# Taking the products of a zero matrix out of a two-block transformer kernel on one core

## The chip, the core and the metric

The kernel runs on one NeuronCore of a Trainium2 chip. The core has TensorE (matrix products, PE in the profile; its weight loads are PEld), VectorE (DVE), ScalarE (ACT), GpSimd (POOL) and SyncE (SP), which run their own instruction streams and meet at semaphores. [...] The metric is the device time of one execution in microseconds, as a median of several runs; less is better.

## What is computed

A token array x of 256 x 1024 goes through two different two-layer transformer blocks, in float32.

```python
def first_block(x, ...):
    for l in range(2):
        x = layer_norm(ALPHA * x + 0.5 * swiglu(x, ffn1...), ln1)
        y = hybrid_mixer(x, w_in[l], ...)          # pooling heads | sparse attention heads, then @ w_out
        x = layer_norm(ALPHA * x + y, ln2)
        x = layer_norm(ALPHA * x + 0.5 * swiglu(x, ffn2...), ln3)

def second_block(x, ctx, ...):                     # 256 latent tokens and 256 context tokens
    for l in range(2):
        h = rms_norm(x) * (1 + sc1) + sh1          # the context alike
        y = even_mixer(h, ...) if l == 0 else odd_mixer(h, ...)   # GQA + HGRN2 | neighbourhood attention
        x = x + g1 * rms_norm(y)
        x = x + g2 * rms_norm(conv_ffn(rms_norm(x) * (1 + sc2) + sh2))
```

Each FFN has 2816 hidden units; the second block's also has a width-3 convolution over tokens. The result is x after both blocks.

## The kernel before

The program is a chain of phases, one for each FFN, mixer part, output projection or norm. Each phase is a block of five instruction streams written by hand, with semaphores inside it and a barrier of all engines at its end (line 207 in the profile). Nothing is reordered: the order in the code is the order on each engine.

Activations lie as [feature, token] tiles of 128 features (`x_T`); weights stream from HBM in 512 KB tiles through two or three buffers. Every large product is made in three passes of rounded float32: ScalarE makes the high part of an operand (`gu_hi`, `x_hi`, `dn_hi`, `h_hi`), VectorE the low part (`gu_lo` and so on), and TensorE multiplies high by high, high by low and low by high. In an FFN phase a loop over 22 hidden tiles does gate and up products of a tile (lines 813 to 831) and the down products of the tile before (line 842), which accumulate in PSUM over all tiles.

At the end of an FFN of the first block the whole sum stands in PSUM as [token, feature], two token tiles of two banks. VectorE and ScalarE normalise it into `z` (`ln_vector`, `ln_scalar`), and TensorE turns `z` back with 16 transposes (`turn_tensor`, line 307), eight for each token tile as soon as that tile is normalised. ScalarE and VectorE apply gain and bias while they copy the result to `x_T`, and the barrier follows. The output projection of the first block's mixers (`out_phase`) ends in the same way; there the first token tile is complete earlier than the second. The token norm before the last FFN (`out_token_phase`) normalises and turns tile by tile (`turn_z`, line 1531).

The second block's norms sum squares over features, which is over partitions, so TensorE does it by products with ones: in `prenorm_phase` (lines 2347 and 2349), and in the norm at the head of the FFN over both streams (`ffn_both_phase`: `norm.sums`, line 521, then `norm.spread`, line 529, which spreads the root over partitions). The first products of that FFN (line 1189) need the normalised tiles (`both_x_hi`) and the first two weight tiles' high parts (`gu_hi`, line 1264).

`idle_products(pe, k, bank, n)` issues n products of a 128x128 zero tile with a moving operand of 512 zero columns into a PSUM bank that nobody reads at the time. A product in plain float32 is two MATMUL instructions in the trace, so n products are 2n instructions of line 315. The calls stand

- at the start, 7 products before `begin.turn_x`, which waits for x's rows (line 635);
- in every FFN phase with a layer norm and in `out_phase`, 2 products before the transposes and 1 behind them;
- in `ffn_both_phase`, 3 before `norm.sums`, 4 behind `norm.spread`, 4 before the down products of the last tile (line 1211);
- in `out_token_phase`, 1 before, 3 between and 1 behind the two groups of transposes;
- in `prenorm_phase`, 11 at its end (4 where it also makes the bias tables of the odd mixer, by the products of line 2264);
- at the end of `odd_attend`, 2.

They stand in TensorE's stream like other products: an instruction behind them starts when they are done and its own semaphores allow it.

Of the kernel before, what the change touches and what calls it, by code (L numbers as in the profile page):

```python
# [41 lines left out]
P = 128  # L42
# [8 lines left out]
BANK = 512  # L51
# [249 lines left out]
def turn_tensor(pe, k, s, z, sem, st=0, bank=4):  # L301

    for tt in range(TT):
        for f in range(FT):
            if f % 4 == 0:
                pe.wait_ge(s["z0_ready" if f == 0 else "z1_ready"], st * TT + tt + 1)
            last = pe.transpose(turned(k, f, bank)[:, tt * P:(tt + 1) * P], z[:, tt, f * P:(f + 1) * P], k.ident[:, :])
            if tt == TT - 1 and f % 2:
                last.then_inc(sem, 1)


def idle_products(pe, k, bank, n):

    for _ in range(n):
        pe.matmul(k.ps[:, bank, :], k.zero[:, :], k.zero[:, :].unsqueeze(1).broadcast_to([P, BANK // P, P]), start=True, stop=True, skip_group_check=True)


def ln_buffers(nc, ctx):
# [373 lines left out]
def ffn_phase(nc, k, w_gate, w_up, w_down, src, ln=None, conv=None, post=None, mod=None, loaded=None, ahead=(), reloads=False, begin=None, early=None, final=None):  # L692
# [23 lines left out]
    with ExitStack() as ctx:  # L716
# [24 lines left out]
        with phase(nc, names) as (block, s):  # L741
# [64 lines left out]
            def _(pe):  # L806
# [72 lines left out]
                        begin.turn_rest(pe, s, fixed)  # L879

                if begin:
                    pe.wait_ge(s["zeroed"], 1)
                    idle_products(pe, k, 0, 7)
                    begin.turn_x(pe, s)
                if ln:
                    for tt in range(TT):
# [7 lines left out]
                    final.turn(pe, s)  # L894
                down(LAST, LAST % 2, end=True)
                if not final:
                    idle_products(pe, k, 7, 2 if ln else 1)
                    turn_tensor(pe, k, s, t_ln.z, s["ln_turned"] if ln else s["po_turned"])
                    idle_products(pe, k, 0, 1)

            @block.scalar
            def _(act):
# [179 lines left out]
def ffn_both_phase(nc, k, b, w_gate, w_up, w_down, conv, gains, loaded, ahead, l):  # L1082
# [23 lines left out]
    with ExitStack() as ctx:  # L1106
# [19 lines left out]
        with phase(nc, names) as (block, s):  # L1126
# [11 lines left out]
            def tiles(eng, step):  # L1138
                for t in range(4):
                    step(t, t % 2, t)  # L1140
                with eng.Fori(0, PAIRS) as j:
                    for n in range(2):
                        step(j * 2 + (4 + n), n, None)
                for t in range(NF - 4, NF):
                    step(t, t % 2, t)
# [26 lines left out]
            def _(pe):  # L1172
# [67 lines left out]
                    if not end:  # L1240
                        last.then_inc(s["pair_done"], 1)

                idle_products(pe, k, 2, 3)
                norm.sums(pe, s)
                norm.spread(pe, s)
                idle_products(pe, k, 3, 4)
                tiles(pe, step)
                idle_products(pe, k, 4, 4)
                down(LAST, LAST % 2, end=True)
                pe.wait_ge(s["h_full"], NF)  # L1250
                for i in range(NF // 2):
# [133 lines left out]
def out_phase(nc, k, chunks, ln=None, post=None, ahead=(), stream=None, raw=None):  # L1385
# [8 lines left out]
    with ExitStack() as ctx:  # L1394
# [7 lines left out]
        with phase(nc, names) as (block, s):  # L1402
# [11 lines left out]
            @block.tensor  # L1414
            def _(pe):
                if ln:
                    for tt in range(TT):
                        for f in range(FT):
                            pe.matmul(k.ps[:, 2 * tt + f // 4, f % 4 * P:(f % 4 + 1) * P], k.x_T[:, f, tt * P:(tt + 1) * P],
                                      k.ident[:, :], start=(f % 4 == 0), stop=False, is_transpose=True, skip_group_check=True)  # L1420
                def products(n, tt, c):
                    rows, m = chunks[n][0].shape[0], n % SLOTS
                    for p, (a, b) in enumerate(((y_hi, w_hi), (y_hi, w_lo), (y_lo, w_hi))):
                        last = pe.matmul(k.ps[:, 2 * tt + c, :], a[0:rows, m, tt * P:(tt + 1) * P], b[0:rows, m, c * BANK:(c + 1) * BANK],
                                         start=False, stop=(n == LAST and p == 2), skip_group_check=True)
                    return last
                rows = chunks[0][0].shape[0]
                for p, (a, b) in enumerate(((y_hi, w_hi), (y_hi, w_lo), (y_lo, w_hi))):
                    pe.wait_ge(s["lo_made"] if p else s["hi_made"], p or 2)
                    for tt in range(TT):  # L1430
                        for c in range(2):
                            last = pe.matmul(k.ps[:, 2 * tt + c, :], a[0:rows, 0, tt * P:(tt + 1) * P], b[0:rows, 0, c * BANK:(c + 1) * BANK],
                                             start=(p == 0 and not ln), stop=False, skip_group_check=True)
                last.then_inc(s["chunk_done"], 1)
                for n in range(1, LAST + 1 - LATE):
                    pe.wait_ge(s["lo_made"], 2 * n + 2)
                    for tt in range(TT):
                        for c in range(2):
                            last = products(n, tt, c)
                    last.then_inc(s["chunk_done"], 1)  # L1440
                for tt in range(TT):
                    for n in range(LAST + 1 - LATE, LAST + 1):
                        pe.wait_ge(s["lo_made"], 2 * n + 2)
                        for c in range(2):
                            last = products(n, tt, c)
                            if n == LAST and (ln or c == 1):
                                last.then_inc(s["tile_done"], 1)
                idle_products(pe, k, 7, 2 if ln else 1)
                turn_tensor(pe, k, s, t.z, s["ln_turned"] if ln else s["po_turned"])
                idle_products(pe, k, 0, 1)  # L1450

            @block.scalar
            def _(act):
# [27 lines left out]
def out_token_phase(nc, k, b, l, ys, stream, raw, early, gain, ahead):  # L1481
# [6 lines left out]
    with ExitStack() as ctx:  # L1488
# [13 lines left out]
        with phase(nc, names) as (block, s):  # L1502
# [11 lines left out]
            def _(pe):  # L1514
# [21 lines left out]
                for p, (a, w) in enumerate(((y_hi, w_hi), (y_hi, w_lo), (y_lo, w_hi))):  # L1536
                    pe.wait_ge(s["lo_made"] if p else s["hi_made"], p or 2)
                    for tt in range(TT):
                        for c in range(2):
                            last = pe.matmul(k.ps[:, 2 * tt + c, :], a[:, 0, tt * P:(tt + 1) * P], w[:, 0, half(c)], start=(p == 0), stop=False,  # L1540
                                             skip_group_check=True)
# [14 lines left out]
                    last.then_inc(s["tile_done"], 1)  # L1556
                pe.wait_ge(s["x_kept"], 2 * TT)
                pe.wait_ge(s["gain_kept"], 2)
                idle_products(pe, k, 4, 1)
                turn_z(0)  # L1560
                idle_products(pe, k, 4, 3)
                turn_z(1)
                idle_products(pe, k, 4, 1)

            @block.scalar
            def _(act):
# [712 lines left out]
def prenorm_phase(nc, k, b, l, streams, ahead=(), first=False, bias=None):  # L2279
# [7 lines left out]
    c0, n = streams[0] * S, len(streams) * S  # L2287
    ALONE, ADDED, OWN = (0, 1, 2), (3, 4), (5, 6, 7)
    with ExitStack() as ctx:
# [5 lines left out]
        with phase(nc, names) as (block, s):  # L2295
# [10 lines left out]
            @block.sync  # L2306
            def _(sp):
                load_ahead(sp, s, ahead)
# [31 lines left out]
            @block.tensor  # L2340
            def _(pe):
                if bias:
                    bias.turn(pe, k, s)
                    bias.products(pe, k, s, range(1))
                for f in ALONE:
                    pe.wait_ge(s["sq_done"], f + 1)
                    pe.matmul(k.ps[:, 0, 0:n], k.ones[:, :], sq[:, f, :], start=(f == 0), stop=False)
                pe.wait_ge(s["acc_done"], 1)
                pe.matmul(k.ps[:, 0, 0:n], k.ones[:, :], total, start=False, stop=True).then_inc(s["sum_done"], 1)
                if bias:  # L2350
                    bias.products(pe, k, s, range(1, Bias.BANKS))
                idle_products(pe, k, 7, 4 if bias else 11)

            @block.vector
            def _(dve):
# [353 lines left out]
def odd_attend(nc, k, b, w, wq, spare, ahead):  # L2709
# [24 lines left out]
    with ExitStack() as ctx:  # L2734
# [13 lines left out]
        with phase(nc, names) as (block, s):  # L2748
            qk_in, v_in = [s["wqk0_in"], s["wqk1_in"]], [s["wv0_in"], s["wv1_in"]]
            cols = odd_columns(w)  # L2750
            O_BANK, Q_BANK, K_BANK, V_BANK = 4, 5, 6, 7
# [51 lines left out]
            def _(pe):  # L2803
# [101 lines left out]
                turn(C)  # L2905
                values(B)
                values(C)
                idle_products(pe, k, Q_BANK, 2)

            @block.vector  # L2910
            def _(dve):
# [1033 lines left out]
```

## Time and profile before

| what | value |
|---|---|
| time, median of 3 runs | 2338.86 us (2337.22 to 2342.8) |
| the profiled execution: its time | 2336.96 us |
| its span, first to last instruction | 2335.2 us |
| mean granted clock of TensorE | 0.987 |
| PE busy | 2257.6 us (97%) |
| DVE busy, ACT busy | 1432.8 us (61%), 1148.1 us (49%) |
| line 315 (products of zeros) | 116 MATMUL instructions |

A busy share is the time in which at least one instruction of the engine was under way, over the span. The granted clock is a mean over the stretch asked for: a stretch of 10 us at 0.83 holds 3.4 us at the lower level and 6.6 us at the upper one. The 1.8 us between span and time lie before the first and behind the last instruction.

### The profile page before, as it was taken

What the parts mean: (1) busy time and instruction counts of PE and PEld (TensorE: products, weight loads), DVE (VectorE), ACT (ScalarE), POOL (GpSimd) and SP (SyncE); (2) the same over time, 40 slices, a digit from 0 to 9 for tenths busy, and PEclk for the clock granted to TensorE, in tenths of its full rate; (3) what the DMA queues carried; (4) which work ended last, traced back from release to release, by engine and by line L of the source; (5) the groups of instructions that cost most, each with busy time, mean ns of one, the idle gap of its engine ahead of it and who ended that gap; (6) DMA issues with size and microseconds to landing.
All of it is one profiled execution on the core that took longest, in us unless ns stands there. A gap on an engine that the chain in (4) does not pass through costs nothing. (4 is left out here: it accounts for less than half of the span.)

```text
span 2335.2 us, 37624 instructions
## 1 busy us (share of the span) xinstructions
PE 2257.6 (97%) x14328; PEld 1837.8 (79%) x14328; DVE 1432.8 (61%) x2345; ACT 1148.1 (49%) x1978; POOL 80.0 (3%) x117
## 2 busy tenths in 40 slices
PE   9999999999999999999999997999999989999998
PEld 7887887888888877887568886688888777877887
DVE  6665367567665457666567666475555544447887
ACT  3444465444443464444477666343433444547555
POOL 0000000000000000000002222000000000000000
PEclk9999999999999999999999999999999979999999
DMA  8886427875887435883121110243433443305663
GB/s 263 271 258 214 93 99 234 260 252 162 261 257 239 116 119 165 261 264 112 37 72 46 47 65 20 73 126 119 125 108 99 145 108 91 100 1 168 193 189 108
DMA packets 390082, 346.76 MB, mean 148 GB/s; under 512 B 24404, under 2 KB 353352, under 8 KB 389448
## 3 DMA queue, kind: packets, MB, share of 16 engines
q1 hardware_dynamic: 380173, 294.55, 42.5%
q10 hardware_dynamic: 9787, 50.52, 5.5%
q8 instruction: 84, 1.38, 0.2%
q14 instruction: 38, 0.31, 0.0%
HBM read 343.99 MB, written 1.05 MB: 148 GB/s over the span
## 5 line engine op out<-in xcount | busy, mean ns | idle before, releaser
L813 PE MATMUL ps<-x_hi_lo,gu_hi 128*128 128x512 f32 x1680 | 423.9, 394 | 1.6 <-DVE gu_sum L1013 1.6
L813 PEld LDWEIGHTS ps<-x_hi_lo,gu_hi 128*128 128x128 f32 x1680 | 305.6, 188 | 80.8 <-issue 17.5
L1013 DVE TENSOR_REDUCE gu_sum<-ps 128x256 f32<-128x512 f32 x220 | 150.6, 689 | 240.4 <-PE ps L815 240.0
L910 ACT ACTIVATE gu_hi<-w_gu 128x1024 fp32r<-128x1024 f32 x218 | 227.4, 1055 | 120.2 <-DVE gu_sum L1013 49.0
L996 DVE TENSOR_TENSOR gu_lo<-w_gu,gu_hi 128x1024 fp32r<-128x1024 f32 x218 | 258.9, 1219 | 18.6 <-ACT gu_hi L910 18.4
L815 PEld LDWEIGHTS ps<-x_hi_lo,gu_lo 128*128 128x128 f32 x1680 | 228.8, 190 | 16.8
L815 PE MATMUL ps<-x_hi_lo,gu_lo 128*128 128x256 f32 x1680 | 233.7, 282 | 0.0
L842 PE MATMUL ps<-dn_hi,h_hi 128*128 128x512 f32 x440 | 173.5, 394 | 5.3 <-DVE h_lo L1042 5.2
L842 PE MATMUL ps<-dn_lo,h_hi 128*128 128x512 f32 x440 | 172.4, 392 | 0.0
L842 PE MATMUL ps<-dn_hi,h_lo 128*128 128x512 f32 x440 | 171.3, 389 | 0.0
L927 ACT ACTIVATE silu<-gu_sum 128x256 f32<-128x256 f32 x88 | 36.8, 418 | 257.2 <-DVE gu_sum L1013 256.5
L1004 DVE TENSOR_TENSOR dn_lo<-w_dn,dn_hi 128x1024 fp32r<-128x1024 f32 x110 | 134.5, 1223 | 15.4 <-ACT dn_hi L915 10.7
L915 ACT ACTIVATE dn_hi<-w_dn 128x1024 fp32r<-128x1024 f32 x110 | 115.6, 1056 | 55.5 <-PE ps L842 55.5
L1178 PE MATMUL ps<-both_x_hi,gu_hi 128*128 128x512 f32 x320 | 124.5, 389 | 0.0
L1178 PE MATMUL ps<-both_x_lo,gu_hi 128*128 128x512 f32 x320 | 124.5, 389 | 0.0
L1178 PE MATMUL ps<-both_x_hi,gu_lo 128*128 128x512 f32 x320 | 124.5, 389 | 0.0
L1345 DVE SCALAR_TENSOR_TENSOR conv<-ps,par,conv 128x510 f32<-128x510 f32 x44 | 30.9, 744 | 129.5 <-ACT conv L1285 129.5
L842 PEld LDWEIGHTS ps<-dn_hi,h_hi 128*128 128x128 f32 x440 | 83.0, 189 | 20.9 <-issue 6.5
L842 PEld LDWEIGHTS ps<-dn_hi,h_lo 128*128 128x128 f32 x440 | 82.6, 188 | 18.1
L1285 ACT ACTIVATE conv<-ps,par 128x512 f32<-128x512 f32 x44 | 31.9, 775 | 131.8 <-PE ps L1178 120.9
L842 PEld LDWEIGHTS ps<-dn_lo,h_hi 128*128 128x128 f32 x440 | 83.0, 189 | 13.3
L1178 PEld LDWEIGHTS ps<-both_x_hi,gu_hi 128*128 128x128 f32 x320 | 60.1, 188 | 12.5
(552 smaller groups left out, 4738.7 us busy)
## 6 DMA issues: line engine op xcount, KB each, us to landing
w_gu<-in_ffn_w_up SPq DMA_DIRECT2D x176, 512.0 KB, 6.3
w_dn<-in_ffn_w_down SPq DMA_DIRECT2D x132, 512.0 KB, 3.5
w_mod<-in_w_mod ACTq DMA_DIRECT2D x64, 768.0 KB, 7.5
w_gu<-in_ffn_w_gate SPq DMA_DIRECT2D x88, 512.0 KB, 5.1
odd_w<-in_odd_w_qkv SPq DMA_DIRECT2D x24, 512.0 KB, 5.2
w_gu<-in_ffn_w_down SPq DMA_DIRECT2D x11, 1024.0 KB, 4.9
hgrn_w<-in_even_w_in SPq DMA_DIRECT2D x20, 512.0 KB, 4.0
wo<-in_w_out SPq DMA_DIRECT2D x2, 4096.0 KB, 13.2
```

The source lines that it names most:

```text
L813: pe.matmul(gu(a), gu_hi[n][:, a, f, :], x_both[:, f, :, :], start=(f == 0), stop=False, skip_group_check=True)
L815: last = pe.matmul(gu(a)[:, 0, :], gu_lo[n][:, a, f, :], x_hi[:, f, :], start=False, stop=(f == FT - 1), skip_group_check=True)
L842: last = pe.matmul(k.ps[:, 2 * tt + c, :], h[n][:, tt * P:(tt + 1) * P], wt[n][:, c * BANK:(c + 1) * BANK], start=(first and p == 0), stop ...
L910: act.activation(gu_hi[n][:, a, :, :], wgu[n][:, a, :, :], ACT.Copy).then_inc(s["w_hi"], 1)
L915: act.activation(dn_hi[n][:, :], wdn[n][:, :], ACT.Copy).then_inc(s["w_hi"], 1)
L927: act.activation(sil[n][:, :], c[n][:, 0, :], ACT.Silu).then_inc(s["act_done"], 1)
L996: last = dve.tensor_tensor(gu_lo[n][:, a, :, :], wgu[n][:, a, :, :], gu_hi[n][:, a, :, :].bitcast(F32), ALU.subtract)
L1004: dve.tensor_tensor(dn_lo[n][:, :], wdn[n][:, :], dn_hi[n][:, :].bitcast(F32), ALU.subtract).then_inc(s["dn_split"], 1)
L1013: dve.reduce_sum(c[n][:, a, :], gu(a).rearrange("p h t -> p t h"), AX.X).then_inc(s["c_ready"], 1)
L1178: last = pe.matmul(gu(n, a), wt[n][:, a, f, :], x[:, f, :], start=(f == 0 and p == 0), stop=(f == FT - 1 and p == 2))
L1285: act.activation(cv[n][:, a, :, :].rearrange("p s t -> p (s t)"), gu(n, a), ACT.Identity, bias=conv.bias(t, a), scale=conv.tap(1, t, a)).t ...
L1345: dve.scalar_tensor_tensor(cv[n][:, a, :, 1:S], streams(n, a)[:, :, 0:S - 1], conv.tap(0, t, a), cv[n][:, a, :, 1:S], ALU.mult, ALU.add).t ...
```

## The change

All calls of `idle_products` and the function itself are removed, with the one wait for the zero tile at the start. The tile is still cleared, since a few other instructions read it. Nothing else changes; every other instruction keeps its place on its engine.

```diff
-def idle_products(pe, k, bank, n):
-    for _ in range(n):
-        pe.matmul(k.ps[:, bank, :], k.zero[:, :], k.zero[:, :].unsqueeze(1).broadcast_to([P, BANK // P, P]), start=True, stop=True, skip_group_check=True)
...
                 if begin:
-                    pe.wait_ge(s["zeroed"], 1)
-                    idle_products(pe, k, 0, 7)
                     begin.turn_x(pe, s)
...
                 if not final:
-                    idle_products(pe, k, 7, 2 if ln else 1)
                     turn_tensor(pe, k, s, t_ln.z, s["ln_turned"] if ln else s["po_turned"])
-                    idle_products(pe, k, 0, 1)
...
-                idle_products(pe, k, 2, 3)
                 norm.sums(pe, s)
                 norm.spread(pe, s)
-                idle_products(pe, k, 3, 4)
                 tiles(pe, step)
-                idle_products(pe, k, 4, 4)
                 down(LAST, LAST % 2, end=True)
...
-                idle_products(pe, k, 7, 2 if ln else 1)
                 turn_tensor(pe, k, s, t.z, s["ln_turned"] if ln else s["po_turned"])
-                idle_products(pe, k, 0, 1)
...
-                idle_products(pe, k, 4, 1)
                 turn_z(0)
-                idle_products(pe, k, 4, 3)
                 turn_z(1)
-                idle_products(pe, k, 4, 1)
...
                     bias.products(pe, k, s, range(1, Bias.BANKS))
-                idle_products(pe, k, 7, 4 if bias else 11)
...
                 values(C)
-                idle_products(pe, k, Q_BANK, 2)
```

## Rows read from the trace of the kernel before

**Rows 1.** The page's part 1: busy us (share of the span) xinstructions of each engine.
```profile
PE 2257.6 (97%) x14328; PEld 1837.8 (79%) x14328; DVE 1432.8 (61%) x2345; ACT 1148.1 (49%) x1978; POOL 80.0 (3%) x117
```

**Rows 2.** Zero-product line: duration ns min/median/max, first and last start, shape.
```profile
L315 PE MATMUL ps<-zero x116: 590/592/1222, 1.0 to 2137.2; 128*128 128x512 f32 x116
```

**Rows 3.** Stretches: busy us (x) of PE, PEld, DVE, ACT, POOL; granted clock, DMA share, GB/s.
```profile
9.00:13.30 4.30, 3.98 (x34) 3.42 (x33) 3.77 (x11) 2.00 (x2) 0.00 (x0) 1.00 1.12 321
1100.00:1110.00 10.00, 7.02 (x15) 2.94 (x14) 7.04 (x19) 6.30 (x13) 0.00 (x0) 0.83 0.71 254
1240.00:1250.00 10.00, 8.20 (x82) 6.48 (x81) 7.52 (x12) 5.49 (x6) 1.48 (x3) 0.83 0.23 65
1885.00:1905.00 20.00, 13.77 (x66) 9.43 (x64) 10.14 (x21) 9.92 (x26) 0.10 (x1) 0.74 0.62 159
2088.00:2104.00 16.00, 10.75 (x90) 6.44 (x84) 8.02 (x14) 8.15 (x20) 0.00 (x0) 1.00 0.00 1
```

**Rows 4.** TensorE's timeline: start, us, instruction, count, [idle before <- releaser], four places.
```profile
1104.04 1.22 PE L2347 MATMUL ps<-squares,ones 128*128 128x512 f32 x1 [2.98 <-ACT squares L2314]
1242.38 0.44 PE L3262 MATMUL ps<-hgrn_cum,hgrn_g_hi 128*128 128x384 f32 x1 [1.80 <-ACT hgrn_e L3452]
1891.71 0.37 PE L2249 MATMUL ps<-ident,rpb_rows 96*64 96x96 f32 x1 [3.41 <-POOL rpb_rows L2245]
2098.47 0.76 PE L2867 MATMUL ps<-ident,odd_e 128*128 128x128 f32 x5 [2.41 <-DVE odd_e L2931]
```

**Rows 5.** TensorE's timeline at the end of the first FFN.
```profile
217.51 1.88 PE L315 MATMUL ps<-zero 128*128 128x512 f32 x4
219.69 2.08 PE L307 MATMUL ps<-ident,ln_z_b 128*128 128x128 f32 x16 [0.30 <-DVE ln_z_b L256]
223.58 1.37 PE L1761 MATMUL ps<-w_in_tok,x_T 128*128 128x448 f32 x3 [0.95 <-PEq L207]
```

**Rows 6.** TensorE's timeline at the end of the first mixer's output projection.
```profile
346.86 1.88 PE L315 MATMUL ps<-zero 128*128 128x512 f32 x4
348.57 2.17 PE L307 MATMUL ps<-ident,ln_z_b 128*128 128x128 f32 x16
```

**Rows 7.** TensorE's timeline: pre-norm before the GQA projection; last tile of the two-stream FFN.
```profile
1109.09 9.60 PE L315 MATMUL ps<-zero 128*128 128x512 f32 x22
1120.33 1.10 PE L2431 MATMUL ps<-gqa_w,h_T 128*128 128x512 f32 x2 [1.64 <-PEq L207]
1819.66 0.47 PE L1211 MATMUL ps<-dn_hi,h_hi 128*128 128x512 f32 x1 [0.59 <-DVE h_lo L1360]
```

**Rows 8.** Timeline, start of the two-stream FFN: its norm and first products.
```profile
1502.34 4.51 PE L315 MATMUL ps<-zero 128*128 128x512 f32 x6 [2.91 <-PEq L207]
1505.72 1.42 DVE L543 TENSOR_TENSOR y_T<-y_T 128x512 f32<-128x512 f32 x2
1506.68 3.90 PE L521 MATMUL ps<-ones,y_T 128*128 128x1 f32 x32
1510.79 3.88 ACT L1264 ACTIVATE gu_hi<-w_gu 128x1024 fp32r<-128x1024 f32 x4
1513.02 5.43 PE L315 MATMUL ps<-zero 128*128 128x512 f32 x8
1517.89 1.49 PE L1189 MATMUL ps<-both_x_hi,gu_hi 128*128 128x512 f32 x4
```

**Rows 9.** TensorE's timeline: token norm before the last FFN.
```profile
2132.24 2.74 PE L315 MATMUL ps<-zero 128*128 128x512 f32 x6
2135.88 1.09 PE L1531 MATMUL ps<-ident,out_z 128*128 128x128 f32 x8 [0.90 <-DVE out_z L1636]
```

**Rows 10.** Instructions on x's raw rows, 0 to 14 us.
```profile
L590 SPq DMA_DIRECT2D x_rows<-in_x x2: 421/423/425, 1.2 to 1.7; - x2
L635 PE MATMUL ps<-ident,x_rows x16: 272/272/273, 8.9 to 10.5; 128*128 128x128 f32 x16
DMA to landing us min/median/max: 3.8/4.3/4.8
```

## The prediction

> **What bounds the kernel now.** I read the page first. TensorE is busy 97% of the span, VectorE 61%, ScalarE 49% [rows 1]: the reader should see that time lost on TensorE is, as a rule, time lost at the end. Then the line of the zero products: 116 MATMULs, mostly 592 ns each, 1222 ns at the longest [rows 2]. Their starts lie about 0.43 us apart where four take 1.88 us [rows 5], so they fill some 50 us of TensorE's time. If that time were on the path, the change would be worth 2%. It is not, which the timeline around each call shows: they mostly fill a wait. Behind the four at 217.51 the transposes still wait 0.30 us for VectorE [rows 5]; behind the 22 at 1109.09 the next product waits 1.64 us for a barrier [rows 7]; behind the eight ahead of 1819.66 it waits 0.59 us for `h_lo` [rows 7]; behind the six at 2132.24 the transposes wait 0.90 us [rows 9]. There the next useful instruction keeps its release time without them.
>
> So the question is the clock. I asked for the granted clock around waits that nothing fills. [...] 1885 to 1905 has 0.74, so 10.4 us, with a wait of 3.41 us [rows 3, 4]. But 2088 to 2104, with a wait of 2.41 us, stays at 1.00 [rows 3, 4]. So of these four the two longest waits were followed by the lower level, of the two shorter ones one was. I price each new wait by the one it is nearest to: like the longest, a fall; like the shorter two, even odds. [...]
>
> [...]
>
> **The change part by part.** Removed are 116 MATMULs and their weight loads; no semaphore that anyone else waits for hangs on them. Losses are positive.
>
> (a) Norm at the end of an FFN, three times followed by dense work. The wait becomes 1.88 + 0.30 = 2.2 us, then 16 transposes, then 223.58 - 221.77 = 1.8 us to the next phase (the transposes' 2.08 us began at 219.69) [rows 5]. Two waits of the size that falls every second time: I take a chance of 0.55 to 0.6, and 2.0 us plus 0.4 for transposes at half speed. 3 x 1.4 = 4.1. The fourth such norm, before the pre-norm, is followed by the wait of 2.98 us that lowers the clock today [rows 4]; I add 0.3. Bounds for the four: 0 to 4 x 3.7.
>
> (b) Norm after an output projection, twice. Here the transposes start straight behind the zeros [rows 6]: the first token tile is ready, and its eight transposes move up by 1.71 us, but the second eight still wait for VectorE, so nothing is gained. From 346.86 to 348.57 + 2.17 = 350.74 [rows 6] and over a barrier like (a)'s 1.8 us, 5.7 us in all, TensorE is left with nothing but these 16 transposes of 0.11 us each. That resembles 1885 to 1905 more than 2088. Fall nearly sure, 2.0 each: 4.0. Bounds 0 to 2 x 3.5.
>
> (c) Pre-norm before the GQA projection: 9.60 + 1.64 less the tail of the last product, 11 us of nothing [rows 7]. The fall is certain, and dense products follow at 1120.33: 2.0 (1.7 to 5.2).
>
> (d) Start of the two-stream FFN. This is the one place where the zeros delay real work. The six at 1502.34 hold back `norm.sums`, which starts at 1506.68 and needs 3.90 us for 32 narrow products, though only its last eight need VectorE's sum, which is complete at 1505.72 + 1.42 = 1507.14 [rows 8]. Without the zeros 24 of the 32 are done by then, and the sum comes some 1.5 us earlier. Behind `spread`, eight zeros run until 1517.89, when the first real product starts, while the last of four weight tiles is ready at 1510.79 + 3.88 = 1514.67 [rows 8]. The weights stream in at that time, so ScalarE will not be 1.5 us earlier; I let the first product start at 1514.5, 3.3 us earlier. The clock will then be low: it loses 2.0 of them, or less where it is low today. Net -1.5 (0 to -3.3).
>
> (e) Down products of the last tile: the wait becomes 3.6 + 0.59 = 4.2 us, longer than any that kept the clock. 2.0 (1.7 to 5.2).
>
> (f) Odd mixer: the clock stays low from the bias tables into its first products. These wait for ScalarE's rounded tiles one by one at first (`odd_h_hi`), so some slack takes a part of a fall's 2.0: 0.8. At that mixer's end two zero products cover a barrier, taken as half a fall: 0.8. Bounds 0 to 5.
>
> (g) Token norm before the last FFN: between the two groups of transposes the wait becomes 2.74 + 0.90 = 3.6 us [rows 9], so a certain fall; then eight transposes at half speed on the path and the last FFN's first products: 2.0 + 0.5 = 2.5.
>
> (h) Start: x's rows are in at 1.7 + 4.8 = 6.5, and the transposes start at 8.9, behind the zeros [rows 10]. They can start 2.4 us earlier, but the clock is then at its lower level, and 16 transposes take 1.7 us longer. Behind them the first weights arrive no earlier. 0 (-2.4 to +1.7).
>
> Taken off: the small waits that TensorE has early in an FFN phase can swallow some of the delay; I estimate 1.0 in all.
>
> Sum: 4.4 + 4.0 + 2.0 - 1.5 + 2.0 + 1.6 + 2.5 + 0 - 1.0 = +14.0 us. Against the profiled execution's 2336.96 us this gives 2351 us. That execution lies 1.9 us below the median of the runs and inside their spread, so I leave 2351.
>
> **The rivals.** What a measurement of this kernel can tell from no change is about 0.3%, 7 us: faster means under 2331.8, slower over 2345.9.
>
> *Falls are rare or short.* Only (c), (e) and (g) fall, at 1.7 each, (f) costs 0.8 and (d) gains its 3.3. That is about +2.6, so 2340 us: no change. For it speaks the row at 2088, where 2.41 us left the clock alone; against it that the wait of 1.80 us at 1242 did not. Chance 0.17.
>
> *Faster: the zeros stood in front of ready work.* (h) gives its 2.4 and (d) its 3.3, and the falls cost nothing, because what follows waits for VectorE, ScalarE or weights anyway: -5.7, 2331.3 us. It decides once all falls together cost less than these gains. Against it: TensorE's 97%, with dense products behind (c), (e) and (g). Chance 0.05.
>
> *Transposes do not hold the clock up.* Then each of the six turns runs its 16 transposes at half speed (about 1 us more on the path), three go into another FFN phase with 16 more, and the clock rises only behind those: some 2.5 us more at six places, 15 on top of the 14, so 2366 us. Against it speaks the stretch of 9.0 to 13.3, where 32 of its 34 matrix instructions are transposes and the clock stays at 1.00 [rows 3]; for it, that zeros ran until just before. Chance 0.07. [...]
>
> **How the numbers follow.** The forecast, a loss of 7 to 22 us around 14, has the remaining 0.71. With the third rival, slower has 0.78, same 0.17, faster 0.05. The range reaches to the first rival's 2340 below and, above, to about half of the third's excess, 2362.
>
> **What would show it.** [...] Wrong: clock rows near 1.00 behind (a) and (b), dense products that are paced by another engine, or (d) giving back more than 3.3.

## The result, and where the time went

The changed kernel takes 2345.69 us (median of 15 runs, 2339.07 to 2353.04) where the kernel before takes 2339.64 (15 runs, 2336.57 to 2342.99). The ratio is 1.0024, with an interval of 1.0016 to 1.0032: about 6 us slower, less than half of the 14 us forecast, and inside what the prediction called the same. The profiled execution took 2346.82 us; its span is 2345.0 us at a mean granted clock of 0.974, where [rows 1] belong to 2335.2 us at 0.987.

Part 1 of the changed kernel's page, which answers to [rows 1]:

```profile
PE 2225.5 (95%) x14212; PEld 1834.5 (78%) x14212; DVE 1433.5 (61%) x2345; ACT 1148.1 (49%) x1978; POOL 80.9 (3%) x117
```

The count fell by the 116 zero MATMULs, 14328 to 14212, but TensorE's busy time fell by only 32 us of the 50 that these had: the rest of the work ran longer at a lower clock. Where it did is read from stretches of the changed kernel's trace (columns as in [rows 3], whose 1100 to 1110 and 1885 to 1905 answer to the third row and the seventh). Which levels a mean is made of is seen in half-microsecond stretches: in the trace of the kernel before, 1103.0 to 1103.5 us reads 1.00 and each of those from 1104.0 to 1107.0 reads 0.50. These are the upper and the lower level below, and from them comes the factor 2 where a mean is turned into time.

```profile
6.70:11.00 4.30, 4.30 (x22) 4.30 (x22) 2.94 (x6) 0.84 (x1) 0.00 (x0) 1.00 1.12 321
284.00:296.00 12.00, 10.36 (x51) 6.75 (x52) 4.67 (x12) 6.47 (x23) 0.53 (x1) 0.72 0.68 252
1105.00:1115.00 10.00, 6.16 (x17) 2.82 (x16) 7.24 (x19) 6.03 (x11) 0.00 (x0) 0.83 0.62 222
1120.00:1135.00 15.00, 8.65 (x16) 3.81 (x17) 4.49 (x10) 4.86 (x9) 0.00 (x0) 0.66 0.27 72
1505.00:1530.00 25.00, 18.57 (x75) 16.25 (x74) 18.97 (x40) 15.05 (x28) 0.00 (x0) 0.66 0.47 133
1820.00:1835.00 15.00, 10.97 (x39) 8.55 (x38) 9.35 (x15) 8.35 (x14) 0.00 (x0) 0.77 0.22 82
1890.00:1910.00 20.00, 13.87 (x48) 8.39 (x47) 10.38 (x20) 7.70 (x16) 0.10 (x1) 0.74 0.64 161
1915.00:1940.00 25.00, 20.20 (x98) 19.74 (x98) 16.11 (x48) 14.09 (x53) 0.00 (x0) 0.52 0.14 39
2138.00:2152.00 14.00, 9.14 (x46) 8.56 (x45) 8.00 (x17) 11.02 (x20) 0.00 (x0) 0.63 0.27 76
```

The low clocks stand behind (c), (d), (e), (f) and (g), as forecast; at (d) and (f) a part of them is there in the kernel before too, where 1505 to 1530 reads 0.83 and 1910 to 1935 reads 0.67. The second row is one that was not: 284 to 296 us is the start of the first mixer's attention, where the change removes nothing. TensorE's timeline at the places that the prediction speaks of:

```profile
6.45 3.64 PE L629 MATMUL ps<-ident,x_rows 128*128 128x128 f32 x16 [6.45 <-DMA x_rows<-in_x]
220.10 2.08 PE L307 MATMUL ps<-ident,ln_z_b 128*128 128x128 f32 x16 [2.02 <-DVE ln_z_b L256]
223.99 2.49 PE L1743 MATMUL ps<-w_in_tok,x_T 128*128 128x448 f32 x6 [1.81 <-PEq L207]
1109.88 4.54 PE L2329 MATMUL ps<-squares,ones 128*128 128x512 f32 x6 [3.84 <-ACT squares L2296]
1126.35 4.47 PE L2412 MATMUL ps<-gqa_w,h_T 128*128 128x512 f32 x5 [11.07 <-PEq L207]
1509.43 6.99 PE L515 MATMUL ps<-ones,y_T 128*128 128x1 f32 x32 [3.58 <-ACT y_T L493]
1521.35 1.22 PE L1179 MATMUL ps<-both_x_hi,gu_hi 128*128 128x512 f32 x2 [2.29 <-ACT both_x_hi L504]
1825.23 0.77 PE L1201 MATMUL ps<-dn_hi,h_hi 128*128 128x512 f32 x1 [4.03 <-DVE h_lo L1347]
1935.84 5.69 PE L2817 MATMUL ps<-odd_w_hi,odd_h_hi 128*128 128x256 f32 x32 [3.97 <-ACT odd_h_hi L2967]
2141.68 1.97 PE L1516 MATMUL ps<-ident,out_z 128*128 128x128 f32 x8 [3.48 <-DVE out_z L1618]
```

The waits came as the prediction sized them: 2.02 us at an FFN's end (2.2 forecast), 11.07 behind the pre-norm (11), 4.03 ahead of the last tile's down products (4.2), 3.48 in the token norm (3.6). What they cost is read by taking the start of one useful instruction in this trace from its start in the trace of before, place after place. Behind the first FFN, 223.99 stands against 223.58 [rows 5]: 0.41 us late, all of it from x's load. Such differences, by the prediction's terms, for the profiled execution above and for a second profile of the same kernel (2347.36 us, the run x7_whole below):

| term | forecast us | measured | second profile |
|---|---|---|---|
| (a) norms at FFN ends | 4.4 | 0.4 | 3.5 |
| (b) norms after output projections | 4.0 | 0.2 | 0.7 |
| (c) pre-norm before GQA | 2.0 | 2.3 | 2.9 |
| (d) start of the two-stream FFN | -1.5 | -0.9 | -0.9 |
| (e) last tile's down products | 2.0 | 2.4 | 2.4 |
| (f) odd mixer, its start and end | 1.6 | -2.4 | -2.8 |
| (g) token norm, last FFN's start | 2.5 | 4.4 | 1.4 |
| (h) load of x | 0 | 0.4 | 0.0 |
| swallowed | -1.0 | (in the terms) | (in the terms) |
| start of two attentions, near 285 and 829 | none | 4.8 | 4.8 |
| the low clock of [rows 3] at 1243, now absent | none | -1.6 | -1.6 |
| sum | 14.0 | 10.0 | 10.4 |

Three things differ from the forecast: (b) costs nearly nothing, (f) gains, and there is a loss of 4.8 us where nothing was removed. And both profiled executions lie 10 us above the profiled execution of before, where the medians lie 6 apart. These are what the experiments are for.

### The profile page after: what moved, and what is told of

Read it like the earlier page. It is cut to its first block and busy times, and to the rows that moved or that the text cites. A ratio compares the mean times of both kernels' runs of the same rounds, so it can differ in the third digit from the quotient of the medians.

```text
span 2345.0 us, 37392 instructions
## 1 busy us (share of the span) xinstructions
PE 2225.5 (95%) x14212; PEld 1834.5 (78%) x14212; DVE 1433.5 (61%) x2345; ACT 1148.1 (49%) x1978; POOL 80.9 (3%) x117
## 3 DMA queue, kind: packets, MB, share of 16 engines
q8 instruction: 83, 1.36, 0.2%
## 5 line engine op out<-in xcount | busy, mean ns | idle before, releaser
L1168 PEld LDWEIGHTS ps<-both_x_lo,gu_hi 128*128 128x128 f32 x320 | 60.1, 188 | 12.6
```

The lines of the kernel that those rows point to most:

```text
L1168: last = pe.matmul(gu(n, a), wt[n][:, a, f, :], x[:, f, :], start=(f == 0 and p == 0), stop=(f == FT - 1 and p == 2))
```

## The experiments

All but one were timed in five rounds against the kernel before on the same chip; us are (ratio - 1) x 2340. One call of the zero product is recorded as two MATMULs, so the 116 records are 58 calls; the edits count calls.

| kernel | median us (runs) | before, us (runs) | ratio, interval | us |
|---|---|---|---|---|
| x1_ends_only | 2341.09 (12) | 2341.34 (25) | 0.9997, 0.9989 to 1.0006 | -0.7 |
| x2_ends_double | 2347.93 (6) | same | 1.0031, 1.0019 to 1.0043 | +7.3 |
| x3_turns_only | 2348.57 (8) | same | 1.0038, 1.0025 to 1.0050 | +8.9 |
| x4_waits_only | 2347.02 (12) | same | 1.0030, 1.0019 to 1.0042 | +7.0 |
| x5_open_only | 2339.65 (11) | 2340.31 (29) | 0.9990, 0.9980 to 1.0000 | -2.3 |
| x6_load_only | 2339.78 (11) | same | 1.0001, 0.9992 to 1.0010 | +0.2 |
| x7_whole | 2346.59 (7) | same | 1.0025, 1.0013 to 1.0036 | +5.9 |
| x8_all_gains | 2337.47 (11) | same | 0.9986, 0.9977 to 0.9995 | -3.3 |
| x9_ffn_norms | 2345.42 (12) | 2341.43 (29) | 1.0014, 1.0000 to 1.0027 | +3.3 |
| x10_proj_norms | 2341.32 (12) | same | 0.9994, 0.9984 to 1.0004 | -1.4 |
| x11_norms_and_waits | 2350.78 (6) | same | 1.0042, 1.0026 to 1.0057 | +9.8 |
| x12_moved | 2340.45 (12) | same | 0.9997, 0.9985 to 1.0008 | -0.7 |
| x13_attend | 2340.52 (12) | 2339.06 (29) | 1.0003, 0.9991 to 1.0014 | +0.7 |
| x14_whole_attend | 2346.40 (11) | same | 1.0032, 1.0022 to 1.0042 | +7.5 |
| x15_gains_attend | 2335.19 (11) | same | 0.9980, 0.9970 to 0.9990 | -4.7 |
| x16_before_again | 2341.86 (1) | same | one run | |
| x17_gains_attend1 | 2334.11 (11) | 2340.74 (21) | 0.9972, 0.9962 to 0.9981 | -6.6 |
| x18_attend1 | 2338.14 (11) | same | 0.9987, 0.9978 to 0.9996 | -3.0 |

**The two ends, (f).** Take the zeros away at the ends of the bias pre-norm and of the odd mixer alone (x1, below), or double them to 8 and 4 calls (x2).

```diff
-                idle_products(pe, k, 7, 4 if bias else 11)
+                if not bias:
+                    idle_products(pe, k, 7, 11)
...
-                idle_products(pe, k, Q_BANK, 2)
```

x1_ends_only: 

> The kernel before without the zeros at the end of the bias pre-norm and of the odd mixer (12 of 116 MATMULs), all others kept. Theory A (those zeros hold the barrier, TensorE being the last engine there): line of the odd mixer's first products starts 4 us earlier and about 1.3 us of it is given back at the lower clock; the odd mixer's end gains 1.4 and gives back 1.0. Together -3.3 us, ratio near 0.9986. Rival B (they fill waits, as the prediction priced them): +1.6 us, ratio near 1.0007.

x2_ends_double: 

> The kernel before with twice the zeros at these two ends (4 products more at the first, 2 more at the second). Theory A: every product added is on the path, 6 x 0.86 = 5.1 us more, ratio near 1.0022. Rival B: there is a wait of about 3 us at the first place to fill, so at most 0.4 us more there and nothing to 1.0 at the second; ratio 1.0000 to 1.0006.

The kernel before, timeline of all engines at the bias pre-norm's end and at the odd mixer's end:

```profile
1922.98 5.34 PE L315 MATMUL ps<-zero 128*128 128x512 f32 x8
1923.08 0.92 DVE L2273 COPY na_bias<-ps 128x64 f32<-128x64 f32 x6 [0.68 <-PE ps L2264]
1928.66 2.00 ACT L2967 ACTIVATE odd_w_hi<-odd_w 128x1024 fp32r<-128x1024 f32 x2 [12.70 <-SPq L2790]
...
2101.76 1.98 PE L315 MATMUL ps<-zero 128*128 128x512 f32 x4
2101.88 0.38 ACT L2982 ACTIVATE y_T<-ps 128x256 f32<-128x256 f32 x1 [1.19 <-PE ps L2879]
2104.04 1.94 PE L1524 MATMUL ps<-ident,x_T 128*128 128x128 f32 x16 [0.30 <-PEq L207]
```

VectorE's last copy ends at 1924.00, but the zeros run until 1928.32, and the next phase begins 0.34 us behind them; at the second place ScalarE is done at 2102.26 and the zeros at 2103.74. TensorE is the last engine to reach both barriers, so its zeros hold all the others. The same place in x1_ends_only and in x2_ends_double:

```profile
1927.34 0.92 DVE L2273 COPY na_bias<-ps 128x64 f32<-128x64 f32 x6 [0.68 <-PE ps L2264]
1928.61 2.00 ACT L2967 ACTIVATE odd_w_hi<-odd_w 128x1024 fp32r<-128x1024 f32 x2 [8.39 <-SPq L2791]
```

```profile
1921.58 9.32 PE L315 MATMUL ps<-zero 128*128 128x512 f32 x16
1921.68 0.92 DVE L2273 COPY na_bias<-ps 128x64 f32<-128x64 f32 x6 [0.68 <-PE ps L2264]
1931.24 2.00 ACT L2967 ACTIVATE odd_w_hi<-odd_w 128x1024 fp32r<-128x1024 f32 x2 [16.69 <-SPq L2790]
```

Without zeros the phase begins 0.35 us behind VectorE's last copy, with double the zeros again 0.34 behind the zeros; counted from VectorE's last copy, that is 3.98 us later than before. In x1's profile the two ends give back 4.15 and 1.31 us and lose 2.33 and 1.09 to the lower clock behind (0.53 in 1928 to 1938 and 0.89 in 2100 to 2115, where the kernel before reads 1.00 in both); -2.0 in sum, as theory A says in sign. Its ratio, -0.7 us with an interval of -2.6 to +1.4, excludes the forecast's +1.6 but does not tell -2.0 from nothing; x2's +7.3 us (4.4 to 10.1) does: the zeros are on the path there.

**The norms, (a) and (b).** Without the zero products around the 16 transposes: both kinds of norm (x3), the ends of FFNs alone (x9, the upper piece) and the output projections alone (x10, the lower).

```diff
-                    idle_products(pe, k, 7, 2 if ln else 1)
                     turn_tensor(pe, k, s, t_ln.z, s["ln_turned"] if ln else s["po_turned"])
-                    idle_products(pe, k, 0, 1)
...
-                idle_products(pe, k, 7, 2 if ln else 1)
                 turn_tensor(pe, k, s, t.z, s["ln_turned"] if ln else s["po_turned"])
-                idle_products(pe, k, 0, 1)
```

x3_turns_only: 

> The kernel before without the zeros around the transposes of the six norms at the ends of FFNs and output projections (36 MATMULs). Prediction on record: 4.4 + 4.0 = +8.4 us, less 1.0 swallowed, ratio near 1.0032. Theory C (a fall there is rare, and behind an output projection the next FFN's start, paced by VectorE and ScalarE, swallows it): 0 to +2 us, ratio 1.0000 to 1.0009. In the trace each of the two places behind an output projection should lose under 0.5 us by the time the second hidden tile is done.

x9_ffn_norms: 

> The kernel before without the 22 or so zero products around the transposes of the norms at the ends of FFNs, (a) alone. On record 4.4 us (ratio 1.0019). (a) and (b) together measured +8.9 us. Theory A, parts add up and (b) is swallowed: +7 to +9, ratio 1.003 to 1.004. Theory B, what the traces of the whole change show at these places (0.6 us in one execution, 3.9 in the other): +1 to +4, ratio 1.0004 to 1.0017.

x10_proj_norms: 

> The kernel before without the zero products around the transposes of the norms after an output projection, (b) alone. On record +4.0 us (ratio 1.0017), two falls with 2.0 each. Theory C, the start of the next FFN is paced by VectorE and ScalarE and swallows the slower transposes: the clock falls, but the first useful products behind are at most 0.5 us late at 375 and 920 us; ratio 0.9995 to 1.0005.

x10 settles (b). There are two such places. Stretches of x10_proj_norms behind the first and behind the second (columns as in [rows 3]):

```profile
350.00:362.00 12.00, 9.38 (x72) 8.51 (x72) 10.73 (x26) 9.79 (x12) 0.24 (x1) 1.00 0.56 187
898.00:906.00 8.00, 6.20 (x41) 5.99 (x39) 7.11 (x18) 6.51 (x9) 0.24 (x1) 0.79 0.53 194
```

At the first the clock stays up without any zeros; it falls at the second alone. TensorE's timeline there, from the transposes of the FFN that follows to its first down product, in x10_proj_norms and in the kernel before:

```profile
900.58 3.60 PE L890 MATMUL ps<-ident,x_T 128*128 128x128 f32 x16 [1.80 <-PEq L207]
...
909.77 2.09 PE L813 MATMUL ps<-x_hi_lo,gu_hi 128*128 128x512 f32 x8
...
915.66 0.47 PE L842 MATMUL ps<-dn_hi,h_hi 128*128 128x512 f32 x1
```

```profile
895.18 1.94 PE L890 MATMUL ps<-ident,x_T 128*128 128x128 f32 x16 [0.94 <-PEq L207]
...
903.95 2.11 PE L813 MATMUL ps<-x_hi_lo,gu_hi 128*128 128x512 f32 x8 [0.40 <-DVE gu_sum L1013]
...
910.26 0.47 PE L842 MATMUL ps<-dn_hi,h_hi 128*128 128x512 f32 x1 [0.47 <-DVE h_lo L1042]
```

With the clock down, the 16 transposes take 3.60 us where they took 1.94. But from the first transpose to the first down product both kernels need 15.08 us (915.66 - 900.58 and 910.26 - 895.18): the waits for `gu_sum` and `h_lo` are gone instead. In the kernel before, TensorE waits for VectorE in the FFN's first tiles, and these waits took up the whole of this fall (8 x 0.21 x 2 = 3.4 us at the lower level in 898 to 906). The forecast's +4.0 lies outside x10's interval, -3.7 to +0.9 us. The other traces agree: in the six profiles without these zeros (the changed kernel's two, x3, x10, x11, x14) the clock falls at 6 of the 12 places, and those six lost between nothing and 0.8 us from the output projection's last product to the FFN's first down product.

(a) measured +3.3 us (0 to 6.3) against 4.4 on record. Its falls come and go: in the changed kernel the transposes at 220.10 ran at full speed behind a wait of 2.02 us, in x9_ffn_norms behind the same wait they did not. In six profiles without these zeros (the changed kernel's two, x3, x9, x11, x14) the clock falls at 9 of 18 such places. From x9_ffn_norms:

```profile
220.27 2.98 PE L307 MATMUL ps<-ident,ln_z_b 128*128 128x128 f32 x16 [2.02 <-DVE ln_z_b L256]
766.89 3.44 PE L307 MATMUL ps<-ident,ln_z_b 128*128 128x128 f32 x16 [2.02 <-DVE ln_z_b L256]
```

x3's +8.9 is more than its halves' +3.3 and -1.4, though its edit is just both of theirs. No run settles why; against the whole change, below, the halves' sum fits and x3's figure does not (with it in their place the parts would make +13.1).

**The waits, (c), (e), (g).** Their zeros alone (x4), and together with those of (a) and (b) (x11).

```diff
-                idle_products(pe, k, 7, 4 if bias else 11)
+                if bias:
+                    idle_products(pe, k, 7, 4)
...
-                idle_products(pe, k, 4, 4)
                 down(LAST, LAST % 2, end=True)
...
-                idle_products(pe, k, 4, 1)
                 turn_z(0)
-                idle_products(pe, k, 4, 3)
                 turn_z(1)
-                idle_products(pe, k, 4, 1)
```

x4_waits_only: 

> The kernel before without the zeros in the three long waits: behind the pre-norm ahead of the GQA projection, ahead of the last tile's down products in the two-stream FFN, and in the token norm (40 MATMULs). Prediction on record: 2.0 + 2.0 + 2.5 = +6.5 us, ratio near 1.0028. Theory C agrees with the first two at +2.3 each and takes +2.5 to +4.5 for the third, +7 to +9 us, ratio 1.0030 to 1.0039. A rival D, that falls cost nothing anywhere since the work behind has slack: 0 to +2 us.

x11_norms_and_waits: 

> The kernel before without the zeros of (a), (b), (c), (e) and (g); those at the start of the two-stream FFN, while x is loaded and at the ends of the bias pre-norm and the odd mixer stay. Theory A, parts add up: 8.9 + 7.0 = +16 us, ratio 1.0068. Theory B, the two do not add up: the whole change's +6 less the -3.3 of the part that gains, +9 us, ratio 1.0038.

x4's +7.0 us (4.4 to 9.8) is the record's 6.5: these three terms stand. x11's +9.8 is near its parts x4, x9 and x10 (7.0 + 3.3 - 1.4 = +8.9); theory A's +16, built on x3's figure, falls.

**The openings, (d) and (h), and all that gains.** The first two calls go in x5, x8 and x12, the last in x6 and x8; x8 and x12 also have x1's edits, and x7 is the whole change.

```diff
-                idle_products(pe, k, 2, 3)
                 norm.sums(pe, s)
                 norm.spread(pe, s)
-                idle_products(pe, k, 3, 4)
                 tiles(pe, step)
...
-                    pe.wait_ge(s["zeroed"], 1)
-                    idle_products(pe, k, 0, 7)
```

x5_open_only: 

> The kernel before without the seven zero products at the start of the two-stream FFN, (d) alone. The three parts tried so far sum to -0.6 + 8.9 + 7.0 = +15.3 us, while the whole change gave +6, so (d) and (h) together would have to give -9 if parts add up. Theory A, parts add up: since (h) lies ahead of a wait for weights, most of the -9 is here, ratio 0.996 to 0.997. Theory B, parts do not add up (a fall of the clock in one place costs less where another has already delayed the phase): the record's -1.5 us, ratio 0.9994, within 0.998 to 1.001.

x6_load_only: 

> The kernel before without the seven zero products while x is loaded, (h) alone. On record: 0 (-2.4 to +1.7). Theory A, parts add up: 0 to -4 us, ratio 0.998 to 1.000. Theory B: +0.4 us, what the start of the whole change's profiled execution shows, ratio 1.000. If the first mixer's attention falls to the lower clock in this kernel too, where nothing near it changed, that fall is not of the norms' zeros.

x7_whole: 

> The whole change once more, beside its parts on the same chip. Theory A, parts add up: its ratio is the product of the parts' ratios, those of (a,b), (c,e,g), the ends, and x5, x6 of this batch. Theory B: it stays at 1.0024 (+6 us) while the parts' sum is +10 us or more.

x8_all_gains: 

> The kernel before without the zeros that hold something up or cost nothing to remove: those at the start of the two-stream FFN, while x is loaded, and at the ends of the bias pre-norm and of the odd mixer; the zeros of all norms, of the pre-norm before the GQA projection, ahead of the last tile's down products and of the token norm stay. Theory A, parts add up: -0.6 - 9 = -9 to -10 us, ratio 0.996. Theory B: -0.6 - 1.1 = -2 us, ratio 0.999, within 0.998 to 1.000.

x5 gives -2.3 and x6 +0.2 us: the record's -1.5 and 0 hold, and theory A's -9 here does not exist. x8 is -3.3, beside -0.7 - 2.3 + 0.2 = -2.8 of its parts. So the whole change (+5.9 here, +5.6 before) is the sum of x1, x4, x5, x6, x9 and x10: -0.7 + 7.0 - 2.3 + 0.2 + 3.3 - 1.4 = +6.1. That the two agree to 0.5 us is in part luck: the intervals of the six parts are 4 to 6 us wide, which leaves their sum uncertain by about 6 us either way (an estimate, the root of the sum of the squared half widths). No run shows that parts do not add up, but for x3.

x12_moved puts four zeros at the odd mixer's start, behind the barrier: 

> The kernel before without the zeros at the start of the two-stream FFN and at the ends of the bias pre-norm and the odd mixer, and with four zeros put at the start of the odd mixer instead, behind the barrier, where TensorE waits 3 to 4 us for the first rounded tile. If the zeros held the barrier and only the clock was their gain, this keeps the 4.15 us that the phase before ends earlier and gives back the 2.4 that the first products of the mixer lose in the kernel without both ends: -5 us against before, ratio 0.998. If the clock does not rise for the four: as without them, -3 us, ratio 0.9988.

Its ratio (-3.5 to +1.9 us) does not tell the second theory's -3 from nothing, but it excludes the -5. Its timeline there shows why:

```profile
1923.44 6.61 PE L315 MATMUL ps<-zero 128*128 128x512 f32 x8 [1.26 <-PEq L207]
1925.39 4.26 ACT L2986 ACTIVATE odd_h_hi<-h_T 128x512 fp32r<-128x512 f32 x8
1929.49 4.39 PE L2835 MATMUL ps<-odd_w_hi,odd_h_hi 128*128 128x256 f32 x32
```

At the lower clock (0.55 in 1923.5 to 1930.0) the four calls take 6.61 us, longer than the wait that they were to fill: `odd_h_hi` was on its way from 1925.39, and the products start at 1929.49. That is 6.01 us behind the phase's first ScalarE instruction (1923.48); in the kernel before, and in x1, it is 2.67.

**The attention, and the kernel before itself.** The loss at 285 and 829 us. Three zero calls are put into before (x13), the whole change (x14) and x8 (x15), where each mixer's projections end: one ahead of the value heads, two behind the last product. x17 (on x8) and x18 (on before) have only one behind it.

```diff
+                idle_products(pe, k, 5, 1)
                 pe.wait_ge(s["rep_ready"], 1)
...
                           stop=True).then_inc(s["cmp_done"], 1)
+                idle_products(pe, k, 5, 2)
```

x16_before_again: 

> The kernel before, unchanged, for a second profile. Theory L: if its time is 2340 us or more, the profile shows the clock at its lower level near 829 us (or 285) and +4.7 us there against the first profile; if it is under 2339 us, the clock is up at both. Rival M: a long execution shows the excess elsewhere.

x13_attend: 

> The kernel before with three zero products more in each of the two mixers, near the end of the phase ahead of the attention: one ahead of the wait for the value heads' input, two behind the phase's last product. Theory L, before loses 4.7 us at the attention in most of its executions: the clock stays up near 285 and 829, the slower group of runs disappears, median 2337 us, ratio 0.998 to 0.9985. Rival M, the two groups of before have another cause: ratio 1.000, or up to 1.0007 if the zeros hold the barrier twice.

x14_whole_attend: 

> The whole change, with the same six zero products put in ahead of the attention. Theory L: the 4.8 us at 285 and 829 go, and what the removed zeros themselves cost is left, +1 to +2 us against before, ratio 1.0003 to 1.001; against x13 it is +4 to +6. Rival M, those falls hang on the removed zeros and move on to the next place: 1.0025 as the whole change.

x15_gains_attend: 

> The part that gained (no zeros at the start of the two-stream FFN, while x is loaded, at the ends of the bias pre-norm and the odd mixer; 0.9986) with the six zero products ahead of the attention. Theory L: -3.3 and -3.5 us add up, ratio 0.997, about 2334 us. Rival M: 0.9986 or a little above.

x17_gains_attend1: 

> The part that gained, with one zero product ahead of the value heads and one, not two, behind the last product ahead of each attention. Theory L, and the second product was the price: the attention starts no more than 0.2 us late, the clock stays up at 285 and 829, 2 us under the kernel with three (2335.2), ratio 0.997. Rival: one product behind is not enough, the clock falls there in part of the executions, ratio 0.998 to 0.999.

x18_attend1: 

> The kernel before with one zero product ahead of the value heads and one behind the last product ahead of each attention, and all its other zeros. Theory L: the clock stays up at both places at no price, ratio 0.9985 (-3.5 us). Rival M, the slower runs of before lose their time elsewhere as well: 0.9993 to 1.000.

Stretches at the two attentions (and the pre-norm behind), in order: a second profile of the unchanged kernel before, x4_waits_only, and x18_attend1. Neither of the first two changes anything ahead of the attention:

```profile
284.00:298.00 14.00, 12.32 (x65) 7.78 (x61) 4.76 (x13) 7.05 (x24) 0.53 (x1) 0.76 0.68 249
1100.00:1116.00 16.00, 12.71 (x36) 6.22 (x36) 11.19 (x30) 8.38 (x16) 0.00 (x0) 0.79 0.50 182
```

```profile
826.00:842.00 16.00, 14.31 (x68) 9.52 (x68) 5.53 (x15) 7.22 (x25) 0.53 (x1) 0.68 0.69 263
```

```profile
284.00:298.00 14.00, 13.70 (x87) 9.40 (x85) 7.51 (x22) 9.15 (x35) 0.53 (x1) 1.00 0.69 263
826.00:842.00 16.00, 15.69 (x106) 11.00 (x101) 8.89 (x27) 9.50 (x35) 0.53 (x1) 1.00 0.69 262
```

The second profile of before took 2341.86 us, 4.9 more than the first. Place by place it lost 1.7 us in the first 100 us, 3.2 at 285 and 1.5 at 1104 to 1125, and gained 1.5 at 1243, where its clock stayed up (1.00 in 1240 to 1250, against 0.83 in [rows 3]). The kernel before falls at the attention too, in some executions; the one that the forecast stood on did not, at either. x1, x4, x5 and x10 lose 4.6 to 4.7 us at 829 in their profiles (0.68 in 826 to 842), x6 4.9 at 285 (0.63 in 284 to 298), all with that code unchanged. In the profiles of all five kernels with calls there (x13, x14, x15, x17, x18) the clock stayed at 1.00 at both places. What it costs is read from TensorE's timeline at the second attention's start, in x13_attend and in x18_attend1:

```profile
828.93 1.96 PE L315 MATMUL ps<-zero 128*128 128x512 f32 x4
829.02 1.02 DVE L1924 TENSOR_TENSOR v_blk<-ps,unit 128x384 f32<-128x384 f32 x2 [0.23 <-PE ps L1819]
831.20 1.10 PE L2022 MATMUL ps<-k_T,q_T 96*128 96x512 f32 x2 [0.30 <-PEq L207]
```

```profile
828.43 1.10 PE L315 MATMUL ps<-zero 128*128 128x512 f32 x2
829.84 1.10 PE L2022 MATMUL ps<-k_T,q_T 96*128 96x512 f32 x2 [0.31 <-PEq L207]
```

With two calls behind the last product the zeros end at 830.89, VectorE at 830.04, and the attention is 1.09 us late, twice; with one it is 0.24 late. So x13 showed no gain (+0.7), and x18, without the second call, does: -3.0 us (-5.1 to -0.9), and its 11 runs lie between 2336.01 and 2339.51 where those of before reach 2345.54. For the kernel before that is theory L. For the whole change theory L missed: it has +1 to +2 us for x14, and x14 measured +7.5 (5.1 to 9.8). The two attentions are clean there, but the clock is low at 322 to 330 and at 868 to 876 (0.79 each), where no earlier profile has it. So rival M is not out: a fall that is kept off in one place could come in a later one. x15's 0.9980 (0.9970 to 0.9990) does not tell the two apart. And x17, whose attentions are clean too, has such a later fall in its profile, which made it 1.7 us late:

```profile
322.00:330.00 8.00, 6.56 (x33) 5.70 (x32) 5.32 (x10) 6.28 (x11) 0.00 (x0) 0.79 0.55 157
```

Even so x17_gains_attend1 is the fastest of all against before, and beats both kernels: 2334.11 us, 0.9972 of before (0.9962 to 0.9981), and 12 us under the changed kernel.

## Why the prediction was wrong

The direction was right, and so was the reading of (c), (e) and (g): there waits of 11.07, 4.03 and 3.48 us were followed by the lower clock (0.66, 0.77 and 0.63 in the stretches above), and time was lost behind them (+7.0 us in x4). At (b) the chance and the price of a fall, and at (f) the path, were wrong: the sum was +14.0, the parts measured one by one make +6.1.

| term | forecast us | measured alone | difference |
|---|---|---|---|
| (c), (e), (g) | 6.5 | +7.0 (x4) | +0.5 |
| (d) | -1.5 | -2.3 (x5) | -0.8 |
| (h) | 0 | +0.2 (x6) | +0.2 |
| (a) | 4.4 | +3.3 (x9) | -1.1 |
| (b) | 4.0 | -1.4 (x10) | -5.4 |
| (f) | 1.6 | -0.7 (x1) | -2.3 |
| swallowed | -1.0 | in the terms | +1.0 |
| sum | 14.0 | +6.1 | -7.9 |

- The price of a fall, 2.0 us with the bounds 1.7 and 5.2, was my estimate, and no run shows it: in the changed kernel's two profiles (c) lost 2.3 and 2.9 us, (e) 2.4 twice, (g) 4.4 and 1.4, while a fall at (b) lost 0 to 0.8. Nor does a run show the 0.4 for slower transposes in (a): behind a fall x9's 16 took 0.90 and 1.36 us more than the 2.08 of [rows 5].
- (c), (e), (g) stand, as sums. So do (d) and (h): the first gate product came 3.0 us earlier in its phase (1521.35 lies 3.46 us behind 1517.89, where the phase began 6.42 us late), 3.3 were forecast; the low clock behind it took 2.1 back, 2.0 were forecast. That is partly luck. The sums ended 0.6 us earlier and not 1.5 (1516.42, 6.42 late, against 1510.58), since their 32 products took 6.99 us and not 3.90 (the clock reads 0.50 in 1509.4 to 1516.4, and 0.91 in 1506.7 to 1510.6 in the kernel before); and what the first gate product then waited for was ScalarE's `both_x_hi`, not the weights.
- (a): 4.4 lies inside x9's 0 to 6.3. Even odds for a fall behind 2 us fit what was seen, 9 falls of 18; of the three FFN ends, the changed kernel's first profile lost 0.0, 0.4 and 0.0 us, its second 1.2, -0.4 and 2.2.
- (b), "Fall nearly sure, 2.0 each", is the step that failed most. The fall came at one of x10's two places, and at 6 of 12 over six profiles; where it came, it cost at most 0.8 us, and nothing in x10. I priced every fall alike, as if dense products followed it; behind (b) an FFN begins, whose first tiles wait for VectorE, and the slower transposes ate the waits for `gu_sum` and `h_lo`. The "1.0 in all" for small waits belonged to this place, and was too small.
- (f), "At that mixer's end two zero products cover a barrier, taken as half a fall: 0.8", and 0.8 at its start, had the wrong sign: -2.4 and -2.8 in the two profiles, and -0.7 with its interval under 1.6 in x1. I asked what TensorE waits for behind its zeros, not who waits for TensorE. At both ends it reaches the barrier last, and x2 shows that each call more there is paid in full. The rival "the zeros stood in front of ready work" was right here, at a place that it did not name.
- The base: "inside their spread, so I leave 2351". The execution of 2336.96 us was one without a fall at the attentions; before's medians are 2339.06 to 2341.43 in six comparisons. Added to 2339.64, the sum would have given 2353.6, so the base hid 2.7 us of the sum's error. It is also most of why the two profiled executions of the changed kernel lie 10 us above that of before, and the medians 6. Before loses time at the attentions too: 3.2 us there in its second profile, and 3.0 us less in x18. Whether any of the 4.8 us is a cost of the change is not shown, since x14 did not win them back.

The rival "falls are rare or short" named 2340 and missed by as much as the forecast; falls were neither rare nor short, but some cost nothing. "Transposes do not hold the clock up", half speed at each of six turns, is out: the 16 transposes at 220.10 took 2.08 us with no zeros ahead, as in [rows 5].

## What to carry to other kernels

Before filling a wait with idle work, find which engine reaches the next barrier last: where that was TensorE, a filler cost its whole length (4.0 us for four calls at the bias tables, x2), and where VectorE still worked until then, two calls a phase went with a clock of 1.00 at both attentions for 0.24 us each (x18). Price a fall of the clock by what stands behind it and by its length: dense products lost 2.3 and 2.4 us at (c) and (e) in the changed kernel's first profile, and an FFN's start with waits for VectorE lost 0 to 0.8 to falls of 3.4 us at (b). It is no rule that an FFN's start loses nothing: behind (g), with 14 x 0.37 x 2 = 10.4 us at the lower level in 2138 to 2152, the last FFN's first products lost 2.2 us. And do not forecast from one profiled execution: look at a second one, and take what differs between the two as the kernel's own scatter.

## What was not expected of the hardware

The same instructions behind the same wait fall to the lower clock in one execution and not in another: 2.02 us of waiting ahead of the transposes left them at 2.08 us in one run and at 2.98 and 3.44 in another, and falls at 285 and 1104 that one profile of the unchanged kernel has and the other lacks, or has shorter, are worth 4.7 us. And at the start the 16 transposes at 6.45 took 3.64 us, 417 ns each, where those of [rows 10] take 272, though the granted clock of 6.7 to 11.0 us reads 1.00 in that trace. The 16 at 900.58 in x10, with the column at 0.50 from 901 to 904 us, have a median of 417 as well. So in these traces the column seems not to show the lower level before its first change.
